# Mixer of a fused two-block kernel: dense projections cut into quarters between the small delta-rule products, a convolution in three parts, and an earlier first inverse

## What was changed

Only the order and the cut of the steps change; the arithmetic is the same. The second half of the z projection and the first gate projections are cut into quarters of four matmuls (`dense_part`). Between them stand the two parts of `spread`, the two of the decay (now `pairs`, which sums the mask and the row terms, and `decay`, the column terms) and the two of `kk` and `qk`. The convolution's twelve tiles are done in three parts (q, k, v), each with its four taps, as soon as that projection is there, and the silu, the squares and the l2 sums follow earlier. The first inverse is a step of its own (`inv`), ahead of the product `qk` and of the last attention values. The first two branch products now stand on both sides of `level1`.

```diff
--- before.py
+++ after.py
@@ -141,26 +141,40 @@
     def one(*names):
         return [(n[:-1].removesuffix("_"), int(n[-1])) for n in names]
 
+    def dz(quarter):
+        return [("part", ("dz", 0, 1, quarter, quarter + 1))]
+
+    def gate(i, first, end):
+        return [("part", ("gate", i // 2, i % 2, first, end))]
+
+    def branch(i, first, end):
+        return [("bp", (i, first, end))]
+
     order = (one("norm1") + lin("lat", 0, 1) + lin("fq", 0) + one("latnorm0", "rows0") + lin("fq", 1)
              + lin("fk", 0, 1) + one("rowcols0") + lin("fv", 0) + one("scores0") + lin("fv", 1)
              + one("scores1", "soft0") + lin("dq", 0) + one("turn0", "soft1", "scores2") + lin("dq", 1)
-             + one("values0", "turn1", "soft2", "scores3") + lin("dk", 0) + one("values1", "turn2", "soft3")
-             + lin("dk", 1) + one("values2", "turn3", "krot0") + lin("dv", 0) + one("values3") + lin("dv", 1)
-             + one("conv0") + lin("uq", 0, 1) + one("conv1") + lin("uq", 2, 3) + lin("uk", 0, 1)
-             + lin("uv", 0, 1) + one("qrot0", "conv2") + lin("dz", 0) + one("scores4", "conv3") + lin("dz", 1)
-             + one("scores5", "soft4", "ga0", "l2_0", "gb0", "turn4", "soft5", "scores6", "spread0", "ga1", "values4",
-                   "turn5", "soft6", "scores7", "natural0", "gb1", "values5", "turn6", "soft7", "decay0", "values6",
-                   "turn7", "kk0", "values7", "qk0", "gate0", "gate1")
-             + one("bp0", "bp1", "level1_0", "bv0", "bv1", "ga2") + [("level", 1)] + one("gb2", "gate2") + [("level", 2)]
-             + one("ga3") + [("level", 3)] + one("gb3", "gate3") + [("level", 4)] + one("br2") + [("level", 5)]
-             + one("br3") + [("wu", 0)] + one("ga4"))
-    fill = [one("gb4", "gate4"), one("ga5"), one("gb5", "gate5"), one("br4"), one("br5"), one("ga6"), one("gb6", "gate6"),
-            one("ga7")]
+             + one("values0", "turn1", "soft2", "scores3") + lin("dk", 0) + one("values1", "turn2", "soft3", "convq0", "convq1", "convq2", "convq3")
+             + lin("dk", 1) + one("values2", "turn3", "krot0", "convk0", "convk1", "convk2", "convk3")
+             + lin("dv", 0) + one("values3", "siluqk0", "squares0")
+             + lin("dv", 1) + one("convv0", "convv1") + lin("uq", 0, 1) + one("convv2", "convv3") + lin("uq", 2, 3)
+             + lin("uk", 0, 1) + one("siluv0") + lin("uv", 0, 1) + one("qrot0", "l2_0") + lin("dz", 0))
+    order += (one("scores4") + dz(0) + one("scores5", "soft4") + dz(1) + one("spread0") + dz(2) + one("spread1", "turn4", "soft5",
+                                                                                                  "natural0", "natural1")
+              + dz(3) + [("evac", ("dz", 1))] + one("scores6", "values4") + gate(0, 0, 1) + one("pairs0") + gate(0, 1, 2)
+              + one("decay0", "turn5", "soft6") + gate(0, 2, 3) + one("pairs1") + gate(0, 3, 4)
+              + one("decay1") + gate(1, 0, 1) + one("scores7", "kk0", "values5") + gate(1, 1, 2) + one("turn6", "kk1", "soft7", "values6")
+              + gate(1, 2, 3) + one("turn7", "inv0", "qk0") + gate(1, 3, 4) + one("qk1", "values7", "gate0", "gate1")
+              + branch(0, 0, 2) + one("level1_0") + branch(1, 0, 2) + one("bv0", "bv1") + [("level", 1)])
+    for s, fill in ((2, gate(2, 0, 2)), (3, gate(2, 2, 4) + one("gate2")), (4, gate(3, 0, 2)), (5, gate(3, 2, 4) + one("gate3"))):
+        order += fill + [("level", s)]
+    order += one("br2", "wu0", "br3")
+    fill = [gate(4, 0, 2), gate(4, 2, 4) + one("gate4"), gate(5, 0, 2), gate(5, 2, 4) + one("gate5"), one("br4"), one("br5"),
+            gate(6, 0, 2), gate(6, 2, 4)]
     for c in range(CHUNKS):
         order += [("scan_v", c)] + fill[2 * c] + [("scan_s", c)] + fill[2 * c + 1]
-    order += one("onorm0", "gb7", "gate7", "br6", "br7")
-    for g in (8, 10):
-        order += [("ga", g), ("gb", g), ("gate", g), ("ga", g + 1), ("gb", g + 1), ("gate", g + 1), ("br", g), ("br", g + 1)]
+    order += one("onorm0", "gate6") + gate(7, 0, 4) + one("gate7", "br6", "br7")
+    for i in (8, 10):
+        order += gate(i, 0, 4) + [("gate", i)] + gate(i + 1, 0, 4) + [("gate", i + 1), ("br", i), ("br", i + 1)]
     return order + [("out", i) for i in range(4)]
 
...
@@ -193,9 +207,8 @@
 
 TWO, CTX, KV = two_order(True), two_order(False), two_order(False, False)
 
-SPOTS_OF = {"l2": 2, "spread": 2, "natural": 2, "decay": 2, "kk": 2, "qk": 2, "level1": 2, "wu": 2,
-            "rot": 2}
-NO_SPOT = ("lin", "gate", "ga", "gb", "br", "bp", "bv", "out", "conv", "squares", "soft", "rows", "norm", "final", "early", "gsum", "gmul")
+SPOTS_OF = {"l2": 2, "level1": 2, "wu": 2, "rot": 2}
+NO_SPOT = ("lin", "part", "evac", "gate", "br", "bp", "bv", "out", "convq", "convk", "convv", "siluqk", "siluv", "decay", "inv", "squares", "soft", "rows", "norm", "final", "early", "gsum", "gmul")
...
@@ -837,13 +850,18 @@
                                      (mix_normed, c, 0) if (name, part, m) == ("fq", 0, 0) else None)
                 mm.then_inc(lin_ready.handle, 1)
 
-            def gate_half(c, i, m):
-
-                u, bank = unit(c, "gate", i // 2, i % 2)
-                w = group(c, "gate", i // 2)
-                dst = lin[:, bank, :] if m else free_unit(c, u)
-                mm = product(dst[:, m * T:m * T + T], w, KD, 512, (2 * (i % 2) + m) * P, act)
-                if m:
+            def dense_part(c, name, i, part, first, end):
+
+                u, bank = unit(c, name, i, part)
+                w = group(c, name, i)
+                dst = lin[:, bank, :] if first else free_unit(c, u)
+                for quarter in range(first, end):
+                    m, k0 = quarter // 2, 4 * (quarter % 2)
+                    for kt in range(k0, k0 + 4):
+                        col = kt * 512 + (2 * part + m) * P
+                        mm = pe.matmul(dst[:, m * T:m * T + T], w[:, col:col + P], act[:, kt, :], start=(kt == 0),
+                                       stop=(kt == KD - 1), skip_group_check=True)
+                if end == 4:
                     mm.then_inc(lin_ready.handle, 1)
 
...
@@ -961,60 +979,67 @@
                                        start=True, stop=True)
                     mm.then_inc(spot_ready.handle, 1)
 
-            def spread(c):
-
-                for j, (r, n, k) in enumerate(((ROWB, H, 1), (ROWA, ROWS, 4))):
-                    banks = free_spot(c, ("spread", 0), j)
+            def spread(c, j):
+
+                r, n, k = ((ROWB, H, 1), (ROWA, ROWS, 4))[j]
+                banks = free_spot(c, ("spread", j))
+                for p in range(PAIRS):
+                    mm = pe.matmul(banks[:, p // 2, p % 2 * T:p % 2 * T + T],
+                                   cst[r:r + n, C_PAIR + p * P:C_PAIR + p * P + P], row[r:r + n, k, :],
+                                   start=True, stop=True)
+                mm.then_inc(spot_ready.handle, 1)
+
+            def natural(c, j):
+
+                if j == 0:
+                    pe.wait_ge(*l2_made.at(c, 1))
+                banks = free_spot(c, ("natural", j))
+                for t in range(TT):
                     for p in range(PAIRS):
-                        mm = pe.matmul(banks[:, p // 2, p % 2 * T:p % 2 * T + T],
-                                       cst[r:r + n, C_PAIR + p * P:C_PAIR + p * P + P], row[r:r + n, k, :],
+                        mm = pe.matmul(banks[:, t, p * P:p * P + P],
+                                       qkv[:, 4 + 4 * j + p, t * P:t * P + P], ident,
+                                       start=True, stop=True, is_transpose=True)
+                mm.then_inc(spot_ready.handle, 1)
+
+            def decay_heads(c, t):
+
+                _, banks, _ = spot_of(c, ("pairs", t))
+                return [banks[:, e, :].rearrange("p (q c) -> p q c", q=PAIRS) for e in range(2)], slice(t * P, t * P + P)
+
+            def pairs(c, t):
+
+                free_spot(c, ("pairs", t))
+                heads, tok = decay_heads(c, t)
+                for e in range(2):
+                    pe.matmul(heads[e], identb[:, :], delta_mask[:, :].unsqueeze(1).to_broadcast([P, PAIRS, P]),
+                              start=True, stop=False, skip_group_check=True)
+                for e in range(2):
+                    first = ROWA + H + e
+                    ones_ = cst[ROWA:ROWA + ROWS, first:first + H - e:2].unsqueeze(2).to_broadcast([ROWS, PAIRS, P])
+                    pe.matmul(heads[e], row[ROWA:ROWA + ROWS, 1, tok], ones_, start=False, stop=False,
+                              skip_group_check=True)
+
+            def decay(c, t):
+
+                heads, tok = decay_heads(c, t)
+                for e in range(2):
+                    for q in range(PAIRS):
+                        mm = pe.matmul(heads[e][:, q, :], head_row(H + 2 * q + e).to_broadcast([ROWS, P]),
+                                       row[ROWA:ROWA + ROWS, 2, tok], start=False, stop=True, skip_group_check=True)
```

(171 more changed lines are left out.)

## The program it belongs to

```python
def hybrid_mixer(h, ...):
    (fox_q, fox_k, fox_v, fox_f, mla_cq, mla_ckv, mla_kr,
     dn_q, dn_k, dn_v, dn_z, dn_b, dn_a, gate_logits) = jnp.split(h @ w_in, splits, axis=-1)
    y_fox = block_causal_attention(fox_q, fox_k, fox_v, ...) @ w_br_fox      # 8 heads, 4 pairs
    y_mla = block_causal_attention(q_full, k_full, mla_v, ...) @ w_br_mla    # 8 heads, 4 pairs
    qkv = jax.nn.silu(causal_short_conv(jnp.concatenate([dn_q, dn_k, dn_v], axis=-1), dn_conv_w))
    cq, ck, cv = jnp.split(qkv, 3, axis=-1)
    q_dn = l2norm(cq.reshape(dn_shape)) * (DN_HEAD_DIM ** -0.5)
    k_dn = l2norm(ck.reshape(dn_shape))
    beta = jax.nn.sigmoid(dn_b)
    g = -jnp.exp(dn_a_log) * jax.nn.softplus(dn_a + dn_dt_bias)
    o = chunk_gated_delta_rule(q_dn, k_dn, v_dn, g, beta)    # 256 tokens, chunks of 64, 8 heads
    o = rmsnorm(o, dn_o_norm) * jax.nn.silu(dn_z.reshape(dn_shape))
    y_dn = o.reshape(b, s, DN_WIDTH) @ w_br_dn
    g_fox, g_mla, g_dn = jnp.split(jax.nn.sigmoid(gate_logits + b_gate), N_BRANCH, axis=-1)
    return (g_fox * y_fox + g_mla * y_mla + g_dn * y_dn) @ w_out
```

## Baseline

| | before |
|---|---|
| time, median of 3 | 2778.16 us (2774.78 to 2778.19) |
| profiled execution: time / span | 2778.05 / 2776.3 us |
| TensorE matmul busy | 2684.1 us, 97% |
| VectorE busy | 1446.1 us, 52% |
| ScalarE busy | 565.5 us, 20% |
| mean granted TensorE clock | 0.985 of full speed |
| chain that ended last | PE 94%, DVE 3%, issue 1%, ACT 1%, DVEq 1% |

### Its profile

How to read it: one execution, slowest core, us unless ns; L and a number is a source line. 1 busy time by engine, 2 the same in 40 slices (tenths; PEclk the granted TensorE clock), 3 DMA queues, 4 the chain that set the end, 5 groups by cost and what they waited for, 6 DMA issues and landing times.

```text
span 2776.3 us, 49115 instructions
## 1 busy us (share of the span) xinstructions
PE 2684.1 (97%) x19874; PEld 2416.0 (87%) x19874; DVE 1446.1 (52%) x2397; ACT 565.5 (20%) x1165; POOL 8.5 (0%) x19
## 2 busy tenths in 40 slices
PE   7999999999999999999999999899997999988999
PEld 6999778988998999877988999769996689966999
DVE  6664254324765676225521666337662566625665
ACT  2111132111111111123211111232113321123111
POOL 0000000000000000000000000000000000000000
PEclk9999999999999999999999999999999999999999
DMA  6554321135556555431125556324443134432342
GB/s 252 217 201 172 114 107 47 48 135 211 188 208 229 188 199 208 152 114 61 47 77 191 209 213 223 133 91 148 157 152 151 68 125 180 159 120 87 125 180 107
DMA packets 50167, 415.98 MB, mean 150 GB/s; under 512 B 4016, under 2 KB 4272, under 8 KB 29584
## 3 DMA queue, kind: packets, MB, share of 16 engines
q1 hardware_dynamic: 49344, 409.34, 40.0%
q0 software_dynamic: 592, 3.41, 0.3%
HBM read 411.69 MB, written 1.05 MB: 149 GB/s over the span
## 4 chain that ended last, share of the span: by engine, by line
PE 94%; DVE 3%; issue 1%; ACT 1%; DVEq 1%; ACTq 0%
PE units L739 30%; PE spots L739 22%; PE units L680 20%; PE spots L1022 4%; PE units L1133 2%; PE spots L710 2%; PE units L1176 1%; PE units L1269 1%; PE units L827 1%; PE units L820 1%; PE spots L719 1%; PE spots L1210 1%; PE spots L1191 1%; PE spots L1200 1%; PE units L1172 1%
## 5 line engine op out<-in xcount | busy, mean ns | idle before, releaser
L680 PE MATMUL units<-normed,weights 128*128 128x256 f32 x1888 | 427.3, 385 | 18.6 <-ACT normed L1337 15.9
L680 PEld LDWEIGHTS units<-normed,weights 128*128 128x128 f32 x1888 | 359.9, 193 | 77.8 <-issue 13.6
L739 PE MATMUL units<-normed,weights 128*128 128x128 f32 x2176 | 273.3, 280 | 15.5 <-DVE normed L1720 9.3
L739 PEld LDWEIGHTS units<-normed,weights 128*128 128x128 f32 x2176 | 259.6, 195 | 29.1 <-issue 12.9
L739 PE MATMUL spots<-normed,weights 128*128 128x128 f32 x2176 | 267.5, 276 | 0.0
L739 PEld LDWEIGHTS spots<-normed,weights 128*128 128x128 f32 x2176 | 256.5, 194 | 0.0
L1337 ACT ACTIVATE mla_q_rope<-units 128x256 f32<-128x256 f32 (+1 forms) x248 | 95.5, 388 | 519.7 <-PE units L739 480.5
L1852 DVE TENSOR_TENSOR delta_new_values<-spots,mla_q_rope 128x256 f32<-128x256 f32 x116 | 49.2, 425 | 278.2 <-PE spots L739 278.2
L739 PE MATMUL units<-hidden,weights 128*128 128x128 f32 x1472 | 180.9, 276 | 0.0
L739 PE MATMUL spots<-hidden,weights 128*128 128x128 f32 x1472 | 180.1, 275 | 0.0
L739 PEld LDWEIGHTS units<-hidden,weights 128*128 128x128 f32 x1472 | 172.0, 192 | 6.7 <-issue 6.7
(11 more groups left out here) (334 smaller groups left out, 3661.6 us busy)
## 6 DMA issues: line engine op xcount, KB each, us to landing
weights<-stream SPq DMA_DIRECT2D x140, 2048.0 KB, 7.7
values_mla_qk_mla_values<-stream SPq DMA_DIRECT2D x24, 2048.0 KB, 8.3
weights<-stream SPq DMA_DIRECT2D x46, 1024.0 KB, 5.1
weights<-stream SPq DMA_DIRECT2D x16, 768.0 KB, 5.4
constants<-consts SPq DMA_DIRECT2D x1, 1094.5 KB, 8.2
residual<-x_in SPq DMA_DIRECT2D x1, 1024.0 KB, 4.9
weights<-stream SPq DMA_DIRECT2D x4, 256.0 KB, 5.0
conv_in<-ctx_in POOLq DMA_DIRECT2D x1, 1024.0 KB, 9.1
```

The lines of the kernel that those rows point to most:

```text
L680: mm = pe.matmul(dst, w[:, kt * width + col:kt * width + col + P], rhs[:, kt, :], start=(kt == 0), stop=(kt == k - 1))
L739: mm = pe.matmul(dst[:, m * P:m * P + P], weights[:, m, kt, :], moving(kt), start=(first and m == 0 and kt == 0), stop=(kt == n - 1), skip ...
```

## On the chip

About level: a run takes 0.19% less time than it did.

The changed kernel takes 2772.34 us (median of 17 runs, 2770.88 to 2773.56) against 2777.71 us for the kernel before (17 runs, 2773.14 to 2780.56). The ratio is 0.9981, 95% interval 0.9974 to 0.9989: 5.4 us faster, less than half of the 12 us forecast, and inside the band of 0.2%.

The account below looks back on a forecast made before the run. TensorE, busy in 97% of the span, was taken as the bound, so reordering could only recover idle or low-clock time. 2778 - 11 (clock) - 2 (earlier inverse) + 1 (new waits) = 2766 us, range 2760 to 2775 us.

Parts of the forecast that it names:

- 12 us forecast: Whole kernel: 11 us from the clock plus 2 us from the inverse, less 1 us of new costs.
- the band of 0.2%: Whole kernel: time within 0.2% of the kernel before, chance 0.13; faster by over 0.2% had 0.80, slower 0.07.
- The low clock: Small products in both mixers: clock of 0.74 and 0.68 costs 12 us; dense quarters between give back 11 us.
- No matmul is added or removed: Reordered products in the mixers: the same matmuls in another order, with 1 us allowed for new waits.
- 1 us for new waits: More frequent bank changes, and convolution between softmax steps: short new TensorE waits costing 1 us.
- The first inverse: First levels, both mixers: TensorE waits about 3 us for VectorE's masks; the earlier inverse removes about 2 us.
- The forecast's route to a slower kernel: Convolution: 7.7 us VectorE blocks delay softmax, copies, evacuations; half exposed costs 23 us, 2788 us total; slower had chance 0.07.

## Review

### Why the prediction was right and wrong

**The low clock was real and the quarters removed it: right.** The forecast read a granted clock of 0.74 and 0.68 in the two stretches of small products, 12 us lost in all, and expected that a quarter of a dense product (about 1.9 us) after every one or two small products gives 11 us back. After the change both stretches show 1.00, and nothing is lost to the clock in either mixer: 12.0 us back. With the small products put side by side again, and all else of the change kept, the clock fell again and cost 5.1 us in each mixer.

**"No matmul is added or removed", and 1 us for new waits: wrong, and this is the step that failed.** The sum took the products to last as long in their new places as in the old ones, and allowed 1 us for everything else that the new order costs. The measured cost is 8.2 us. From the start of the MLA query's up-projection to that of the output projection, the changed kernel's mixers take 264.74 and 264.75 us; with the products side by side again they take 265.75 and 265.79 us, with 5.1 us lost to the low clock in each. So interleaving costs 5.1 - 1.0 = 4.1 us per mixer, 8.2 us in all. **That is the main cause of the outcome: the interleaving ate 8.2 us of the 12 us that the clock gave back**, by lost overlap, change-overs and waits. By the starts of the matmuls in the two traces, the cost per mixer is, in us ("side by side" is the kernel with the small products back to back again):

| what | side by side | changed | cost |
|---|---|---|---|
| mask and rotary part of the scores, and spread | 6.8 | 8.6 | 1.8 |
| dense products (same records, more change-overs) | 149.25 | 150.4 | 1.2 |
| TensorE idle | 0.92 | 1.56 | 0.6 |
| kk and qk (two halves of 1.99 us at full clock) | 3.98 | 4.36 | 0.4 |
| decay's column and row terms (at full clock 3.76 and 3.64) | 7.4 | 7.8 | 0.4 |

These sum to 4.4 us. Against it, the product of the first level takes 0.25 us less in the changed kernel (1.74 us; in the other a wait cuts it in two and it took 1.99 us), which leaves 4.1 us. For kk, qk and the decay the full-clock durations stand in the middle column, since the clock was low in part of that run.

- The largest is the lost overlap. The rotary products and the two spread parts stand on different input partitions and ran partly at once: 14 records took 2.43 us where, with a dense quarter between the parts, 8 take 1.92 us. With the parts joined again, the 2.43 us were back. The Trainium skill ("TensorE: Matmul & The Clock Gate", section "The mechanism") says that a weight load overlaps matmuls in flight only where their row groups (strips of input partitions) differ. The 3.84 us of the 16 records apart against some 2.4 us together agree with that; no run separates the overlap of the loads from that of the matmuls themselves.
- Next to it stand waits, 1.56 us per mixer against 0.92 us with the products side by side. The first branch product waited 0.94 us for its PSUM bank, because the sigmoid that empties it may start only when the last attention values product is done (they share a tile), and that product now stood right ahead. With the two last small products swapped the wait was gone and each mixer was 1.0 us shorter.
- The dense cost of 1.2 us is read from the traces; no run isolated it. That it comes from the change-overs is argued and not shown: a quarter between small products holds TensorE 1.92 us, half of a 16-record stretch 1.83 us.

The rest of the change, the earlier first inverse and the moved convolution, was forecast at 2 us of gain and gave 0.5 us in this comparison: without what the low clock cost, the mixers take 261.1 and 260.8 us before and 260.6 and 260.7 us with the products side by side. So the mixers gained 12.0 - 8.2 + 0.5 = 4.3 us, where the forecast had 11 + 2 - 1 = 12 us.

**The first inverse: it does its work, but its gain is lost in the net.** The forecast had TensorE wait 3 us in both mixers for VectorE's masks of the first levels and expected the earlier inverse to take away 2 us. With the inverse put back behind the last values product each mixer took 1.56 us more, so it is worth 3.1 us in the new order, more than forecast. Yet TensorE's idle time in a mixer is 1.55 us after against 1.4 to 1.5 us before: new waits of 0.94, 0.40 and 0.22 us took the place of the old ones. The 1 us that the forecast allowed for new waits was a third of their 3.1 us over both mixers.

**The convolution in three parts doesn't hold TensorE up: right.** The forecast's route to a slower kernel, 7.7 us blocks of VectorE work that delay softmax and the emptying of banks, didn't come about. In the changed kernel TensorE's only waits between 366 and 460 us are these. None is at the convolution: the tile `conv_in` in the second line is used again there, for the copies of the `natural` product.

```profile
PE units L693 <- ACT values_mla_qk_mla_values L1367: 0.9, 1, 0.9
PE spots L954 <- DVE conv_in L2081: 0.4, 1, 0.4
PE spots L937 <- DVE probabilities L2027: 0.2, 1, 0.2
```

**That the account is right** shows in the run with two of the costs removed (spread parts joined behind two quarters, last values product ahead): each mixer took 3.1 us less than in the changed kernel (261.63 us), about the 1.8 us of overlap, 0.94 us of wait and two change-overs fewer. In all it took 2768.05 us, ratio 0.9963 (0.995 to 0.9977) to the kernel before, 2 us from the forecast of 2766 us.

**What stays open.** Two amounts outside the mixers aren't explained. At the turn of the layer loop TensorE loses 2 us, with VectorE waiting 7.3 us for nothing that the profile shows, against 5.5 us. All five kernels with quarters have 6.8 to 7.3 us here, and the one with the products side by side has 5.5 us. This fits the equal totals of that kernel and the changed one (2772.8 and 2772.3 us): the changed one is 2 us shorter in the mixers and 2 us longer at the turn. Why the order in the mixer does this wasn't tried. And the traces differ by 4.8 us (2776.3 and 2771.5 us). With 4.3 us gained in the mixers and 2.1 us lost at the turn, they leave 2.6 us of gain behind the second output projection, most of it the second block, whose program is the same. There the traced execution lost 22.1 us to low clock after and 25.5 us before, and the traces of the five variants of the changed kernel lost 17 to 22 us and took 1260.9 to 1263.5 us against 1264.1 us in the changed kernel itself. Whether the change causes the gain there isn't known; a difference of 2 or 3 us between whole times can come from this part alone.

### What to carry to other kernels

A stretch of small products that lowers TensorE's clock can be cured by dense work between them, but the cure is priced by what it parts: leave products on different partitions next to each other, and put the dense pieces elsewhere. Before a reorder is costed by "the same matmuls", look in the trace for records that start within some tens of ns of another line's: they overlap, and a cut between them costs what they overlapped. And check which PSUM bank the first product behind a block needs, and what must be done before it is emptied.

### What the runs showed of the hardware that was not expected

- The clock fell where a single stretch of 4.1 us of small products had one dense quarter of 1.9 us ahead of it, and the loss hit the dense quarters behind it (16 records in 5.41 us instead of 3.72 us). With two quarters, 3.7 us, ahead of the same stretch the clock stayed at 1.00 in the traced execution. The Trainium skill ("TensorE: Matmul & The Clock Gate", section "What's actually happening") says that the gate knows only full and half rate. The traces agree: from 433 to 442 us of the kernel before the granted clock is 0.50, and the 0.74 over 427.0 to 446.8 us is a mixture of that and 1.00.
- A mixer's length repeats to within 0.05 us between the two layers where the clock is full (264.74 and 264.75 us, 263.74 and 263.75, 261.64 and 261.63), while the whole times of one kernel spread over 2.7 us (the changed one, 17 runs) to 7.4 us (the one before, 17 runs). Effects of 1 us are read from such a stretch, not from the total.
